# A causal depthwise conv on TensorE: from 128-row diagonal matrices to 32-row matmuls with four tokens out

### What is the reference?

```python
h = rms_norm(x, norm1_g[l]) * (1.0 + scale1) + shift1
proj = h @ w_in[l] + b_in[l]
a_in, s_in, gates = jnp.split(proj, [2 * D_CONV, 2 * D_CONV + 2 * D_SGU], axis=-1)

a_val, a_gate = jnp.split(a_in, 2, axis=-1)
a = a_val * jax.nn.sigmoid(a_gate)
a = causal_dwconv(a, conv_dw_w[l], conv_dw_b[l])          # 31 taps, 1024 channels
a = jax.nn.silu(layer_norm(a, conv_ln_g[l], conv_ln_b[l]))
y_a = a @ w_conv_out[l]
...
merged = jax.nn.sigmoid(g_a) * y_a + jax.nn.sigmoid(g_b) * y_b
x = x + gate1 * (merged @ w_out[l])
```

### What was edited?

The conv is done in another layout. The GLU result is stored by token modulo 4: four arrays `[.., f, q]` with q = token / 4. A matmul takes 32 rows (32 channels, one quarter r of the partitions) and gives 128 outputs: four tokens (f) by 32 channels. Its matrix holds 34 shifts (31 taps and 3 more) by 4 tokens by 32 channels; a block of 128 channels takes 34 x 4 matmuls of Q = M/4 columns (161, 192 and 160 in the stages) into four banks, one for each quarter. The matrices are built by one VectorE instruction for each block, into three places of which the third is used once per stage. Bias, squares, LayerNorm sums (by a block-diagonal matrix of ones), mean, deviation and swish are done in this layout, on 32 groups `4 j + r` of Q columns; SyncE then copies each group back to channels on partitions, in four DMAs of 32 partitions by Q values from SBUF to SBUF. The y_a matmuls read columns in the order (f, q), and the product with the gate undoes that order. The lead of stage 0 grows from 2 to 4 tokens.

```diff
@@ TensorE
-                for j in range(CC):
-                    for s, (c0, n) in enumerate(s_.mix):
-                        b_ = bank("cmm", t, j, s)
-                        if s == 0:
-                            pe.wait_ge(*ev("dg", t, j))
...
-                        mm(b_[:, :n], [(dgs[j % 3][:, k, :], abuf[:, j, c0 + k:c0 + k + n]) for k in range(CONV_K)]
-                           ).then_inc(*did("cmm", t, j, s))
+                for j in range(CC):
+                    cb = [bank("cmm", t, j, r) for r in range(4)]
+                    pe.wait_ge(*ev("dg", t, j))
...
+                    for m in range(NM):
+                        for r in range(4):
+                            rows = slice(32 * r, 32 * r + 32)
+                            q = (m + 2) // 4
+                            ins = pe.matmul(cb[r][:, :Q],
+                                            lhsT=dgs[DG_AT[j]][rows, m, :, :].rearrange("p f c -> p (f c)"),
+                                            rhs=abuf[rows, j, (m + 2) % 4, q:q + Q], start=(m == 0),
+                                            stop=(m == NM - 1))
+                    ins.then_inc(*did("cmm", t, j))
...
-                            mm(b_[:, :n], [(onesC[:], S[:, j, c0:c0 + n]) for j in range(CC)]).then_inc(
-                                *did("lnm", t, s))
+                        mm(b_[:, :Q], [(lnw, ac16[:, i, 0:Q]) for i in range(NG)]).then_inc(*did("lnm", t))
...
-                            pe.wait_ge(*ev("a2", t, CC - 1))
-                        mm(b_[:, :n], [(wcs[:, 0, k, c], a2[:, k, c0:c0 + n]) for k in range(CC)]).then_inc(
+                            pe.wait_ge(*ev("a2", t))
+                        mm(b_[:, :n], [(wcs[:, 0, k, c], a2[:, k, :, c0 // 4:(c0 + n) // 4]) for k in range(CC)]).then_inc(
@@ SyncE, new, called as channels(t) in every stage before the loads of the residual
+            def channels(t):
+                Q = ST[t].Q
+                for j in range(CC):
+                    for r in range(4):
+                        sp.wait_ge(*ev("a2p", t, 4 * j + r))
+                        for f in range(4):
+                            sp.dma_start(out=a2[32 * r:32 * r + 32, j, f, 0:Q],
+                                         in_=a2p[32 * f:32 * f + 32, 4 * j + r, 0:Q]).then_inc(*did("a2", t, by=16))
@@ ScalarE
-                    for s, (c0, n) in enumerate(s_.mix):
-                        act.wait_ge(*ev("cmm", t, j, s))
-                        if j == 0 and s == 0:
-                            act.wait_ge(*ev("vn", t, nT - 1))
-                        act.activation(out=acb[:, j, c0:c0 + n], in_=bk("cmm", t, j, s)[:, :n], func=AF.Identity,
-                                       bias=V("cdb", j), scale=1.0).then_inc(*did("ac", t, j, s))
+                    act.wait_ge(*ev("cmm", t, j))
+                    if j == 0:
+                        act.wait_ge(*ev("vn", t, nT - 1))
+                    for r in range(4):
+                        act.activation(out=acb[:, 4 * j + r, 0:Q], in_=bk("cmm", t, j, r)[:, :Q],
+                                       func=AF.Identity, bias=V("cdb4", 4 * j + r), scale=1.0).then_inc(
+                            *did("ac", t, j, r))
...
-                    act.activation(out=a2[:, j, 0:s_.M], in_=acb[:, j, 0:s_.M], func=AF.Silu, bias=V("clb", j),
-                                   scale=V("clg", j)).then_inc(*did("a2", t, j))
+                    for i in range(4 * j, 4 * j + 4):
+                        act.activation(out=a2p[:, i, 0:Q], in_=acb[:, i, 0:Q], func=AF.Silu, bias=V("clb4", i),
+                                       scale=V("clg4", i)).then_inc(*did("a2p", t, i))
@@ VectorE
+        DG_AT = (0, 1, 2, 0, 1, 0, 1, 0)
+        DG_BEFORE = (None, None, None, 0, 1, 3, 4, 5)
             def conv_build(t, j):
-                if j >= 3:
-                    dve.wait_ge(*ev("cmm", t, j - 3, 1))
+                if DG_BEFORE[j] is not None:
+                    dve.wait_ge(*ev("cmm", t, DG_BEFORE[j]))
                 dve.tensor_tensor(
-                    out=dgs[j % 3][:, :, :], in0=identb[:, :].unsqueeze(1).broadcast_to([128, CONV_K, 128]),
-                    in1=wj.unsqueeze(2).broadcast_to([128, CONV_K, 128]), op=ALU.mult).then_inc(*did("dg", t, j))
+                    out=dgs[DG_AT[j]].rearrange("p m f c -> p (m f) c"),
+                    in0=eye4[:, :].unsqueeze(1).broadcast_to([128, NM * 4, 32]),
+                    in1=wj.unsqueeze(2).broadcast_to([128, NM * 4, 32]), op=ALU.mult).then_inc(*did("dg", t, j))
...
-                        dve.scalar_tensor_tensor(out=abuf[:, j, lo:lo + n], in0=bk("val", t, j, s)[:, :n],
-                                                 scalar=V("b_aval", j), in1=tm("sg", t, j, s)[:, :n], op0=ALU.add,
-                                                 op1=ALU.mult).then_inc(*did("glu", t, j, s))
+                        dve.scalar_tensor_tensor(
+                            out=abuf[:, j, :, lo:lo + n // 4],
+                            in0=bk("val", t, j, s)[:, :n].rearrange("p (q f) -> p f q", f=4), scalar=V("b_aval", j),
+                            in1=tm("sg", t, j, s)[:, :n].rearrange("p (q f) -> p f q", f=4), op0=ALU.add,
+                            op1=ALU.mult).then_inc(*did("glu", t, j, s))
...
-                        dve.tensor_tensor(out=sa[:, :n], in0=sa[:, :n], in1=bk("ya", t, j, s)[:, :n],
-                                          op=ALU.mult).then_inc(*did("mya", t, j, s))
+                        by4 = sa[:, :n].rearrange("p (q f) -> p q f", f=4)
+                        dve.tensor_tensor(out=by4, in0=by4, in1=bk("ya", t, j, s)[:, :n].rearrange(
+                            "p (f q) -> p q f", f=4), op=ALU.mult).then_inc(*did("mya", t, j, s))
```

More of the change, by code:

```diff
@@ L47, in __init__ @@
         self.half = own // 2
-        self.glus = ((0, self.A // 2), (self.A // 2, self.A // 2))
+        g = -(-self.A // 8) * 4
+        self.glus = ((0, g), (g, self.A - g))
         self.mix = ((0, self.half + self.lead), (self.half + self.lead, self.half))
+        pre = self.lead - 2 if self.lead else 0
+        self.n2 = ((pre, self.mix[0][1] - pre), self.mix[1])
+        self.Q = self.M // 4
         self.nrm = ((0, width // 2), (width // 2, width // 2))
@@ L54, in __init__ @@
         self.h2 = 2 - self.lead
-        self.a0 = 30 - (skip - glu0)
+        self.q0 = 8 - (skip - glu0) // 4
 class Cfg:
@@ L191, in plan_buffers @@
         for j in range(CC):
-            for s in range(2):
-                bank.put(("cmm", t, j, s), ("ac", t, j, s))
+            for r in range(4):
+                bank.put(("cmm", t, j, r), ("ac", t, j, r))
             ada(t, ADA_CONV[j])
@@ L202, in plan_buffers @@
             if g == 0:
-                for s in range(2):
-                    bank.put(("lnm", t, s), ("mean", t, s))
-                    bank.put(("lnq", t, s), ("var", t, s))
+                bank.put(("lnm", t), ("mean", t))
+                bank.put(("lnq", t), ("var", t))
             ada(t, ADA_U.get(g, ()))
@@ L270, in _build @@
     mask_d = din("maskT", [128, 128])
-    ident_d = din("ident", [128, 128])
+    eye4_d = din("eye4", [128, 32])
+    onesp_d = din("ones_p", [128, 128])
     w_ada_d = din("w_ada", [48, 128, SLOT_E])
@@ L291, in _build @@
         x = X[:, :].rearrange("p (k t) -> p k t", t=TM)
-        acb = X[:, 0:CC * TM].rearrange("p (c t) -> p c t", t=TM)
+        TQ = TM // 4
+        NG = 4 * CC
+        acb = X[:, 0:CC * TM].rearrange("p (g q) -> p g q", q=TQ)
         vall = X[:, 0:6 * 1024].rearrange("p (n c) -> p n c", c=1024)
         XB = X[:, CC * TM:].bitcast(BF16)
-        a2 = XB[:, 0:CC * TM].rearrange("p (c t) -> p c t", t=TM)
+        a2 = XB[:, 0:CC * TM].rearrange("p (c f q) -> p c f q", f=4, q=TQ)
         ub = XB[:, CC * TM:2 * CC * TM].rearrange("p (c t) -> p c t", t=TM)
-        dgs = [XB[:, i * CONV_K * 128:(i + 1) * CONV_K * 128].rearrange("p (k c) -> p k c", c=128) for i in range(3)]
+        NM = CONV_K + 3
+        DGE = NM * 128
         G = sb("G", [128, HK * TM // 2], F32)
         gbuf = G[:, :].bitcast(BF16).rearrange("p (c t) -> p c t", t=TM)
-        AW = HALO + TM
-        AWW = CC * AW // 2
-        abuf = G[:, 0:AWW].bitcast(BF16).rearrange("p (c t) -> p c t", t=AW)
+        AQ = 8 + TQ
+        AWW = CC * AQ * 2
+        abuf = G[:, 0:AWW].bitcast(BF16).rearrange("p (c f q) -> p c f q", f=4, q=AQ)
         vn = G[:, AWW:AWW + 3072].bitcast(BF16).rearrange("p (n c) -> p n c", c=1024)
@@ L311, in _build @@
         h = sb("h", [128, KC, TM + 2], BF16)
-        S = sb("S", [128, KC, TM], BF16)
+        S_ = sb("S", [128, KC * TM], BF16)
+        S = S_[:, :].rearrange("p (k t) -> p k t", t=TM)
+        ac16 = S_[:, 0:CC * TM].rearrange("p (g q) -> p g q", q=TQ)
+        acsq = S_[:, CC * TM:].rearrange("p (g q) -> p g q", q=TQ)
+        a2p = ac16
+        DG_AT = (0, 1, 2, 0, 1, 0, 1, 0)
+        DG_BEFORE = (None, None, None, 0, 1, 3, 4, 5)
+        dgs = [d.rearrange("p (m f c) -> p m f c", f=4, c=32)
```

(127 more changed lines are left out.)

59 lines of the change are left out of this document (26 added, 33 removed).

### Where does the old version spend its time?

The page is one execution under the profiler, slowest core; times in us unless marked ns, Lnnn a source line. Parts: engine busy times, 40 slices in busy tenths (PEclk is TensorE's granted clock), DMA queues, the critical chain, the costliest instruction groups (busy, mean ns, idle before and its releaser), DMA issues.

```text
span 3798.6 us, 65207 instructions; the slowest of 8 cores (3771.1 to 3798.6 us)
## 1 busy us (share of the span) xinstructions
PE 3550.0 (93%) x25760; PEld 2400.6 (63%) x25760; DVE 1542.4 (41%) x2612; ACT 966.6 (25%) x1690; POOL 235.2 (6%) x449
## 2 busy tenths in 40 slices
PE   0499899898999999999999999999999998999997
PEld 0377577575777757555555566556776775777775
DVE  0233422454256434432245524553354225643643
ACT  1212211343033311221143402332123114321321
POOL 0000000000000000000000000000000000000000
PEclk9699899999999999999999999999999999999998
DMA  8999867699776875145656656548824776758754
GB/s 191 172 153 163 148 113 129 139 163 182 137 130 113 156 167 110 28 84 100 128 126 129 121 103 115 101 88 157 187 58 80 131 131 125 134 102 139 120 107 102
DMA packets 106524, 480.83 MB, mean 127 GB/s; under 512 B 11248, under 2 KB 40048, under 8 KB 67824
## 3 DMA queue, kind: packets, MB, share of 16 engines
q0 software_dynamic: 64080, 409.01, 61.1%
q1 hardware_dynamic: 42144, 67.65, 6.2%
HBM read 868.28 MB, written 17.30 MB: 233 GB/s over the span
## 4 chain that ended last, share of the span: by engine, by line
PE 84%; DMA 9%; DVE 2%; ACT 2%; SPq 1%; issue 1%; DVEq 0%; POOL 0%; ACTq 0%; POOLq 0%
PE bank L495 37%; PE bank L669 29%; PE bank L684 15%; DMA xs<-xT 6%; PE bank L646 3%; DMA slot<-w_ada 1%; ACT h L706 1%; DMA slot<-w_in 1%; SPq L437 1%; DMA slot<-w_so 1%; DMA G<-wspT 1%; DVE rstd L853 0%; SPq L435 0%; DVE X L880 0%; DVE dt L858 0%
## 5 line engine op out<-in xcount | busy, mean ns | idle before, releaser
L669 PE MATMUL bank<-h,slot 128*128 128x322 bf16 (+1 forms) x8448 | 1252.3, 310 | 37.0 <-ACT h L706 17.7
L669 PEld LDWEIGHTS bank<-h,slot 128*128 128x128 bf16 x8448 | 824.5, 98 | 461.1 <-issue 48.5
L495 PE MATMUL bank<-h,slot 128*128 128x320 bf16 (+5 forms) x5376 | 815.2, 310 | 39.3 <-DMA slot<-w_so 17.6
L495 PEld LDWEIGHTS bank<-h,slot 128*128 128x128 bf16 x5376 | 522.7, 98 | 308.5 <-issue 45.8
L684 PE MATMUL bank<-G,slot 128*128 128x320 bf16 (+1 forms) x4224 | 612.3, 308 | 0.0
L810 ACT ACTIVATE tmp<-bank,vecs_s 128x320 f32<-128x320 f32 (+1 forms) x528 | 331.8, 634 | 994.5 <-PE bank L669 994.4
L684 PEld LDWEIGHTS bank<-G,slot 128*128 128x128 bf16 x4224 | 413.3, 98 | 198.0
L1091 DVE SCALAR_TENSOR_TENSOR tmp<-bank,vecs_s,tmp 128x320 f32<-128x320 f32 (+1 forms) x528 | 302.2, 572 | 424.9 <-ACT tmp L810 424.6
L1094 DVE SCALAR_TENSOR_TENSOR tmp<-bank,vecs_s,tmp 128x320 f32<-128x320 f32 (+1 forms) x528 | 302.5, 573 | 56.4 <-DVE tmp L1091 1.8
L1125 DVE SCALAR_TENSOR_TENSOR X<-bank,dv,X 128x320 f32<-128x320 f32 (+1 forms) x192 | 110.0, 573 | 451.2 <-PE bank L684 451.1
L495 PE MATMUL bank<-X,slot 128*128 128x320 bf16 (+2 forms) x1536 | 239.4, 309 | 8.3 <-DVE X L1013 5.3
(11 more groups left out here) (92 smaller groups left out, 1657.2 us busy)
## 6 DMA issues: line engine op xcount, KB each, us to landing
slot<-w_up POOLq DMA_DIRECT2D x132, 1024.0 KB, 10.0
slot<-w_in POOLq DMA_DIRECT2D x96, 1024.0 KB, 11.9
slot<-w_dn POOLq DMA_DIRECT2D x96, 704.0 KB, 7.5
slot<-w_ada POOLq DMA_DIRECT2D x48, 1024.0 KB, 21.5
slot<-w_out POOLq DMA_DIRECT2D x24, 1024.0 KB, 13.6
xs<-xT SPq DMA_DIRECT2D x96, 192.0 KB, 9.3
xs<-xT SPq DMA_DIRECT2D x112, 160.0 KB, 9.0
slot<-w_co POOLq DMA_DIRECT2D x24, 512.0 KB, 12.0
```

Of the source, the lines that this page charges most:

```text
L495: ins = pe.matmul(psap, lhsT=l, rhs=r, start=(i == 0), stop=(i == n - 1))
L669: ins = pe.matmul(b_[:, :n], lhsT=wu[jf][:, k, c], rhs=h[:, k, lo:lo + n], start=(k == 0), stop=(k == KC - 1))
```

### How fast was the old version?

| | |
|---|---|
| time, median of 3 runs | 3810.09 us |
| the profiled execution: its time | 3800.17 us |
| its span on the slowest core | 3798.6 us (the cores: 3771.1 to 3798.6) |
| PE busy | 3550.0 us, 93% |
| DVE busy | 1542.4 us, 41% |
| ACT busy | 966.6 us, 25% |
| granted TensorE clock, mean of each core | 0.977 to 0.980 |

### Faster or slower?

The edit cost 4.5% of the run time.

The kernel with the change takes 3979.03 us (median of its four runs) where the kernel before takes 3810: slower by 4.5%, ratio 1.0447 with a 95% interval of 1.0431 to 1.0463. The predicted 3790 us and its range of 3745 to 3880 both missed.

The account below looks back on a forecast made before the run. It took TensorE to bound the kernel, with matrix builds limiting the new conv. Saved 39 + 26 + 10 less 60 given back nets 15 us, perhaps a few more from VectorE's reciprocals: 3790 us, range 3745 to 3880.

Parts of the forecast that it names:

- for 32 rows I estimate 0.2: Copies back to channels on SyncE's queue: each 32-row issue put at 0.2 us, so 128 take 26 us per stage.
- The cost given back: Before y_a in each stage: swishes about 13 us, copies 26 plus 2 to land, against 8 before; 20 us more, 60 in all.
- strongest way to slower: Copy issues cost 0.74 us: 95 us of copies per stage, 89 more than before, about 4000 us; slower in all had 0.18.
- The chance of 0.18 for slower: Whole kernel: faster by over 2% was given 0.05, within 2% 0.77, slower 0.18.
- The old conv's 217.8 us: TensorE's busy time in the old conv over three stages, estimated by columns at 79, 66 and 66 us.
- if the row groups ran one after another: Conv matmuls not in parallel: the conv would save nothing and the time be about 3885 us; no separate chance given.
- The saving in the conv: New conv about 40 us per stage: 39 us saved in stage 1, 26 in stage 2, 10 counted in stage 0.
- VectorE's other work: Builds inside the conv come behind VectorE's normalised v, which ends some 9 us into the conv.
- The prediction's term for stage 0: Stage 0's DMA engines near nine tenths busy: an earlier conv mostly turns into waits for weights, 10 us saved.
- The row groups do run side by side: Conv's 32-row matmuls: four row groups assumed to run in parallel, though no row or run showed it.
- The price that was predicted, 4.0 us: Conv matmuls per block of channels: 136 pairs of weight load and one-column matmul at 0.94 us over 32, 4.0 us.

### Why was the prediction wrong?

The change does the depthwise conv with 32-row matmuls that give four tokens by 32 channels, and brings the result back to channels on partitions with 128 small SBUF-to-SBUF copies per stage, through SyncE's queue. The prediction was 3790 us, a little faster, in a range of 3745 to 3880; the kernel went from 3810 to 3979 us.

**The main cause is the issue of the copies.** SyncE's queue takes 0.63 us for each, so 128 take 81 us from a stage's first swish on, and the matmuls that read them (y_a) wait 225 us in three stages, against 3 before. With the copies left out the kernel took 3784.7 us, 0.991 of the kernel before. With the same bytes in 16 copies per stage instead of 128 it took 3820.0 us, within 0.3% of before. With half of the rows in each copy it stayed at 3986 us (one run). So it is the number of issues on one queue, not bytes, pieces or the DMA engines. With half of the issues moved to ScalarE's queue, the wait fell from 225 to 143 us, and the kernel to 3891 us.

**The step that failed: "for 32 rows I estimate 0.2".** The prediction had two measured issues of 128 rows, 0.33 us in calm and 0.74 under load, and scaled down by rows. The copies of 32 rows took 0.59 us in the median and of 16 rows 0.59 too; 256 pieces of 32 partitions took 0.61. A quarter of the rows gave nothing off. The cost given back was put at 20 us a stage, 60 in all, and it was 222. The prediction did name this as its strongest way to slower, at 0.74 us and 4000 us. That rival was right in mechanism, and its total came near in part by luck: it counted 267 us given back and 75 saved, where 222 and 50 were measured. The chance of 0.18 for slower was too low: both rows at hand, 0.33 and 0.74, lay above the number that was used, and each of them gives a net loss (0.33 x 128 is 42 us, with 2 to land and less the 8 before 36 a stage, 108 in three, against 75 saved, or about 3843 us; that price alone would still have been within the range).

**Two sums of the prediction don't close.** The old conv's 217.8 us were split into 79, 66 and 66, which is 211; by columns it is 82, 68 and 68, and the trace has 81, 69 and 68. And if the row groups ran one after another, so that nothing were saved, its own terms give 3810 + 60 = 3870 us, not 3885. Neither decided the outcome.

**The saving in the conv was the second term that missed, by less.** It was put at 39, 26 and 10 us in stages 1, 2 and 0; the stretches say 41, 17 and minus 8.
- Stage 1 is right, and for the reason given: about 40 us, 10.5 behind VectorE's other work (9 was predicted) and then one build of 4.70 us and a copy of 0.57 per block. Without the copies back to channels it was 41 us, and 37 when half of the conv's matmuls were left out as well.
- Stage 2 misses by 9. The builds set the pace there too (30.3 us from the first of the five builds that fall inside the conv to its end, against 29.6 in stage 1), but VectorE came to them 20.4 us after the conv could start and not 10.5: it had waited 20.0 us for the store of the previous stage's output before it could add v's bias. In the kernel before it waited there as well, 11.3 us, and TensorE, with 8.5 us of matmuls per block, ran through the conv without a gap. Why the store landed later no run varied.
- Stage 0 misses by 18. There VectorE's builds waited 26.0 us for TensorE, and TensorE had idle gaps of 2.6 to 3.9 us between runs of some 126 pairs of weight load and small matmul, 25.6 us in all. In each of the eight gaps one 16 KB packet of the DMA queue marked "instruction" was moved, which says that TensorE used up its instructions faster than they came. With half of the conv's matmuls left out (and no copies back), the gaps before the conv's matmuls in three stages went from 26.7 us to 1.6 and stage 0's stretch from 86 us to 68. The granted clock over stage 0's stretch was 0.65, part of the time the level of 1.2 GHz, where the old conv, busy without a gap, had 2.4 GHz throughout. The prediction's term for stage 0, 10 us, rested on waits for weights alone; these hardly changed (4.9 us at the merge before, 6.2 after).

**The row groups do run side by side, as the prediction took it.** 136 matmuls of 192 columns took 3.00 us in stage 1 where the granted clock was 1.00 (4.5 to 4.9 us where it was about 0.6). One after another they would take 136 x 84 ns = 11.4 us, with 84 ns as half of what a matmul of 384 columns takes there (5.37 us for 32). That is 3.8 times faster. The price that was predicted, 4.0 us, came from one-column matmuls on all rows (0.94 us for 32) and was somewhat high. The Trainium skill, "TensorEngine Tiling (Array Packing)", Key Properties, says that different tiles can execute weight loads and matmuls in parallel; the 3.00 us agrees.

**The price is a rate of issue and not a delay.** The Trainium skill, "DMA: Bandwidth & Descriptors", Latency and other measured facts, gives about 600 ns until the first byte of a DMA issued by SyncE or ScalarE. In this case the issue itself holds the queue for a median of 590 ns, so that 128 in a row come one after another, at 81 us; the number is alike, but here it is a rate, not a delay that overlaps. The Trainium skill, "DMA: Bandwidth & Descriptors", Rules for kernel authors, says that spreading DMAs over the issuing engines saves only issue time; here the issue time was the main loss, and 64 copies on ScalarE's queue beside 64 on SyncE's brought the kernel to 3891 us.

**The waits also cost clock.** In the 79 us wait of stage 1 the granted clock was 0.54, and the first 8 matmuls after it took 2.72 us against 1.46. With a later group (6.83 against 5.37) that is about 3 us in that stage. In stage 2 the first 8 matmuls took 2.29 us before the change too, after a wait of 1.4 us. So the clock cost little beside the waits.

### What carries over to other kernels?

Price a relayout by DMA by the number of issues on its queue before its bytes: on the path of a waiting TensorE, 128 issues were 81 us and 16 issues of the same bytes 10. An issue doesn't get cheaper with fewer rows, so when the only rows at hand are of larger transfers, take their price as it stands and not scaled down. And a cut of TensorE's columns by packing row groups pays only where nothing else then sets the pace: here it was VectorE's builds of 4.7 us per block, and when it got to them, in two stages, and the supply of TensorE's instructions in the one with busy DMA engines, so that 226 us of conv became 176 and not the 72 that 3.00 us per block would give. A delay of VectorE that TensorE's longer work had hidden (20 us for a store) came to light with it.

### What did the runs show of the hardware?

- An issue from SyncE of an SBUF-to-SBUF copy took 0.59 us in the median with 32 partitions x 1 piece, 0.59 with 16 partitions, 0.61 with 32 partitions x 8 pieces (16 in a row took 10.46 us in stage 1 and 15.26 in stage 0). ScalarE's queue took 0.63 us each (40.37 us for 64) at the same time as SyncE's. A load from HBM of 128 partitions took 0.48 us (2.90 for 6).
- Four row groups in turn gave 22 ns per matmul of 192 columns and weight load (3.00 us for 136), close to the columns alone: 34 x 80 ns is 2.7 us at 2.4 GHz.
- Such a stream is not kept up: in stage 0, with the DMA engines 0.93 busy, TensorE had gaps of 2.6 to 3.9 us between runs of some 126 pairs of load and matmul, each with one 16 KB packet of the instruction queue in it, and in stages 1 and 2 gaps of up to 3.2 us.
